# Hybrid short-conv and sparse-attention layer on 8 cores: warm-up, first transfers and the last squared rows are rearranged

## Chip, cores and metric

One Trainium2 chip, 8 cores, one program on all of them. Each core computes one block of 128 query rows of the layer. The time is the device time of the slowest core, in microseconds (us).

## What is computed

The reference normalises x (1024 x 1024) by rows, projects it once, and runs two groups side by side: a gated short convolution, and attention in which an indexer picks at most 256 keys for each query. Both are gated, projected, normalised and added to x.

```python
xn = rms_norm(x, norm_pre_g)
proj = einsum("bsd,dp->bsp", xn, w_in)      # h, B, C, z, q, k, v, z, q_idx, k_idx, w_idx
y_conv = short_conv_mixer(h, b_gate, c_gate, conv_w) * silu(z_conv)
score = einsum(w_idx, relu(q_idx . k_idx))  # 4 heads of 64; the top 256 admissible keys are kept
o = softmax attention of q on the kept keys, 8 heads of 64
x = x + rms_norm(concat(y_conv, y_attn) @ w_out, norm_post_g)
```

## The kernel before, in words

Every core needs K for all 1024 positions, the indexer's key (`ki`) for all, and V, and everything else for its own 128 rows. Products are made in float32 accuracy out of three fast products: each operand is split into a rounded part (`xh`, `whi`: ScalarE, ACT below, rounds) and a rest (`xl`, `wlo`: VectorE, DVE, for x; mostly GpSimd, POOL, for weights), and `three` multiplies high by high, low by high and high by low. TensorE (PE) runs one long list of such products of 512 columns.

The order on each engine is written out by hand, with semaphores between engines. All loads go through SyncE's queue (SP) in the order of the code: first `first_a`, which holds the gains, the first half of x's first block (512 columns), the first `ki` weights (64 columns) and K's first weights (256 columns); then the second half of x's first block, and so on, up to the rows of x (`rows[0]` to `rows[7]`), whose sums of squares ACT makes (`square_rows`).

The start: PE multiplies the identity `ident` by itself nine times (`WARM_UP`), each a pair of instructions in the records, then waits for `wi_lo`, `x_hi`, `first_hi` in turn. The first 16 products go over two halves of x with the `ki` weights and K's first two column blocks, then `k_second(0, 2)`, a third column block, follows.

The middle: `stdT` is the root of the eight sums of squares, `rstd` its reciprocal (DVE), and `norm_rows` spreads `rstd` over all columns by PE transposes. `rbc` is its copy by ACT, `scale_k` scales K by it. `logits(j)`, j from 0 to 7, makes the indexer's scores of one head and half; ACT applies relu in place, DVE adds it to `key` (`add_head`). Three banks are shared by the eight logits, so `logits(j)` from j = 3 on waits for `key_step`, the add of three steps before. `k_second(k, 3)` makes K's fourth column block. After `key` is ready, DVE and ACT search for each query's threshold over some 60 us, beside PE's work on q, V and the convolution.

## Time and profile before

| | |
|---|---|
| median of 3 runs | 189.27 us (189.27 to 189.63) |
| the profiled execution | 189.36 us |
| its span on the slowest core (core 5) | 187.6 us |
| spans of the 8 cores | 185.8 to 187.6 us |
| PE busy | 180.1 us, 96% of the span |
| DVE, ACT, POOL busy | 126.7, 128.2, 115.3 us |
| moved by DMA | 37.79 MB, mean 202 GB/s |

The span runs from the first to the last instruction of one core. The time of the execution is the slowest core's and about 1.8 us longer than its span (189.36 against 187.6).

### The profile page before, as it was taken

What the parts mean: (1) busy time and instruction counts of PE and PEld (TensorE: products, weight loads), DVE (VectorE), ACT (ScalarE), POOL (GpSimd) and SP (SyncE); (2) the same over time, 40 slices, a digit from 0 to 9 for tenths busy, and PEclk for the clock granted to TensorE, in tenths of its full rate; (3) what the DMA queues carried; (4) which work ended last, traced back from release to release, by engine and by line L of the source; (5) the groups of instructions that cost most, each with busy time, mean ns of one, the idle gap of its engine ahead of it and who ended that gap; (6) DMA issues with size and microseconds to landing.
All of it is one profiled execution on the core that took longest, in us unless ns stands there. A gap on an engine that the chain in (4) does not pass through costs nothing.

```text
span 187.6 us, 2865 instructions; the slowest of 8 cores (185.8 to 187.6 us)
## 1 busy us (share of the span) xinstructions
PE 180.1 (96%) x972; PEld 152.3 (81%) x972; DVE 126.7 (68%) x320; ACT 128.2 (68%) x227; POOL 115.3 (61%) x72
## 2 busy tenths in 40 slices
PE   6999999999899999999999999999999999999990
PEld 6888888898668888888888888998877878889970
DVE  0545820569779988758899978945167978696544
ACT  3566676456788678758687777539647889988460
POOL 1122200070593968769939999829993596899900
PEclk9999999999999999999999999999999999999997
DMA  6899999629999554554965339997546664793002
GB/s 175 226 296 344 326 321 289 241 54 267 297 303 225 144 205 147 117 112 54 340 141 127 157 107 328 307 270 249 193 127 234 208 171 176 221 300 145 0 3 112
DMA packets 13727, 37.79 MB, mean 202 GB/s; under 512 B 1792, under 2 KB 4352, under 8 KB 13712
## 3 DMA queue, kind: packets, MB, share of 16 engines
q1 hardware_dynamic: 13568, 37.34, 66.9%
q10 hardware_dynamic: 144, 0.26, 0.4%
q8 instruction: 8, 0.13, 0.3%
q14 instruction: 7, 0.06, 0.1%
HBM read 34.39 MB, written 0.52 MB: 186 GB/s over the span
## 4 chain that ended last, share of the span: by engine, by line
PE 95%; DVE 1%; issue 1%; ACT 1%; DVEq 0%; POOL 0%; ACTq 0%; POOLq 0%
PE banks L640 20%; PE banks L642 20%; PE banks L641 20%; PE banks L768 8%; PE banks L937 4%; PE banks L922 4%; PE banks L911 3%; PE banks L653 2%; PE banks L722 1%; PE banks L723 1%; PE banks L789 1%; PE banks L706 1%; PE banks L712 1%; PE banks L708 1%; PE banks L790 1%
## 5 line engine op out<-in xcount | busy, mean ns | idle before, releaser
L551 POOL TENSOR_TENSOR wlo<-wraw,whi 128x1024 fp32r<-128x1024 f32 x18 | 43.0, 2402 | 17.5 <-ACT whi L976 17.5
L640 PE MATMUL banks<-whi,xh 128*128 128x512 f32 x72 | 28.1, 390 | 0.0
L642 PE MATMUL banks<-whi,xl 128*128 128x512 f32 x72 | 28.0, 389 | 0.0
L641 PE MATMUL banks<-wlo,xh 128*128 128x512 f32 x72 | 28.0, 389 | 0.0
L976 ACT ACTIVATE whi<-wraw 128x1024 fp32r<-128x1024 f32 x20 | 20.8, 1052 | 6.5 <-DMA wraw<-units 6.5
L551 POOL TENSOR_TENSOR more_lo<-more_raw,more_hi 128x1024 fp32r<-128x1024 f32 x9 | 21.5, 2396 | 5.5 <-ACT more_hi L976 5.5
L640 PE MATMUL banks<-xh,whi 128*128 128x512 f32 x52 | 20.4, 393 | 0.0
L641 PE MATMUL banks<-xl,whi 128*128 128x512 f32 x52 | 20.3, 390 | 0.0
L642 PE MATMUL banks<-xh,wlo 128*128 128x512 f32 x52 | 20.3, 390 | 0.0
L1096 ACT ACTIVATE junk_low<-key,cand 128x512 bf16<-128x512 f32 (+1 forms) x16 | 13.3, 829 | 6.5 <-DVE cand L1337 4.8
L1096 ACT ACTIVATE junk_high<-key,cand 128x512 bf16<-128x512 int16 (+1 forms) x16 | 12.3, 771 | 5.6 <-DVE cand L1337 4.2
L642 PEld LDWEIGHTS banks<-whi,xl 128*128 128x128 f32 x72 | 13.5, 188 | 2.8
L641 PEld LDWEIGHTS banks<-wlo,xh 128*128 128x128 f32 x72 | 13.5, 188 | 2.8
L640 PEld LDWEIGHTS banks<-whi,xh 128*128 128x128 f32 x72 | 13.5, 188 | 2.7
L1178 DVE SCALAR_TENSOR_TENSOR xl<-xraw,first_a,xh 128x1024 fp32r<-128x1024 f32 (+1 forms) x9 | 9.7, 1099 | 7.4 <-ACT xh L988 7.4
L579 POOL TENSOR_TENSOR wlo<-wraw,whi 128x256 fp32r<-128x256 f32 (+1 forms) x2 | 3.7, 1880 | 17.7 <-ACT whi L1034 17.7
L1398 DVE TENSOR_TENSOR PT<-banks,PT 128x512 fp32r<-128x512 f32 x16 | 10.3, 685 | 4.6 <-ACT PT L1139 4.4
L573 POOL TENSOR_SCALAR KH<-Kf 128x1024 fp32r<-128x1024 f32 x4 | 11.1, 2778 | 3.0 <-DMA Kf<-rotG 3.0
L988 ACT ACTIVATE xh<-xraw,first_a 128x1024 fp32r<-128x1024 f32 (+1 forms) x9 | 8.6, 962 | 5.7 <-DMA xraw<-xT 3.9
L1386 DVE CUSTOM_DVE_ANT_0 Pr<-banks,bias 128x1024 f32<-128x1024 f32 x8 | 9.5, 1217 | 3.9 <-PE banks L911 3.9
L642 PEld LDWEIGHTS banks<-xh,wlo 128*128 128x128 f32 x52 | 9.8, 188 | 2.1
L640 PEld LDWEIGHTS banks<-xh,whi 128*128 128x128 f32 x52 | 9.8, 188 | 2.0
(236 smaller groups left out, 472.0 us busy)
## 6 DMA issues: line engine op xcount, KB each, us to landing
wraw<-units SPq DMA_DIRECT2D x24, 512.0 KB, 5.4
more_raw<-units SPq DMA_DIRECT2D x9, 512.0 KB, 5.2
rows<-x_rows SPq DMA_DIRECT2D x8, 512.0 KB, 16.4
xraw<-xT SPq DMA_DIRECT2D x6, 512.0 KB, 11.6
whi_raw<-units SPq DMA_DIRECT2D x4, 512.0 KB, 6.6
adm<-admit SPq DMA_DIRECT2D x2, 512.0 KB, 6.5
iqraw<-w_iq_tables SPq DMA_DIRECT2D x1, 532.0 KB, 20.3
iqraw<-w_iq SPq DMA_DIRECT2D x1, 520.0 KB, 19.2
```

Source lines behind the costliest of these rows:

```text
L551: g.tensor_tensor(unit_lo(n), unit_raw(n), unit_hi(n).bitcast(F32), ALU.subtract).then_inc(S["w_lo"], 1)
L573: g.tensor_scalar(KH[:, b, :], Kf[:, b, :], 1.0, None, ALU.mult).then_inc(S["k_hi"], 1)
L640: mm(acc, lh, rh, start=first, stop=False)
L641: mm(acc, lh, rl_, start=False, stop=False)
L642: return mm(acc, ll, rh, start=False, stop=last)
L768: i = mm(acc, unit_raw(n)[:, cols], xg[:, k, :], start=(k == 0 and cb % 2 == 0), stop=(k == KB - 1 and cb % 2 == 1), skip_group_check=True)
L976: A(unit_hi(n), unit_raw(n), ACT.Copy).then_inc(S["v_w_hi"] if n in V_UNITS else S["w_hi"], 1)
L988: A(xh[:, k, cols], raw, ACT.Copy, scale=gain[:, k:k + 1]).then_inc(S["x_hi"], 1)
L1096: A(junk_of(step)[:, cols], src, ACT.Sign, scale=-1.0, bias=cand[:], accum_out=below[:]).then_inc(S["below_ready"], 1)
L1178: V.scalar_tensor_tensor(xl[:, k, cols], raw, gain[:, k:k + 1], xh[:, k, cols].bitcast(F32), ALU.mult, ALU.subtract).then_inc(S["x_lo"], 1)
L1386: V.tensor_tensor_reduce(Pr[:, a % 3, :], banks[:, b0:b0 + 2, :].rearrange("p b s -> p (b s)"), bias[:], -SCALE, BIG, ALU.add, ALU.min, nm ...
L1398: V.tensor_tensor(PT[:, a % 2, part, 1, :], pb[2 + hf].rearrange("p (j s) -> p j s", s=P), PT[:, a % 2, part, 0, :].bitcast(F32), ALU.subt ...
```

## The change

PE's warm-up multiplies `ones`, which DVE now sets, and has seven products before and one behind the wait for `first_a`. `first_a` is split in two transfers: gains, x and `ki` weights, and then K's first 256 columns (`first_w`). Of x's first 512 columns ACT rounds 256 and DVE 256; the rounding of the first `ki` weights goes from DVE to POOL. `rows[6]` and `rows[7]` are issued ahead of the swap of `kk`, the last three squares and the root stand ahead of `qiH` on ACT, the reciprocal ahead of the rotated adds on DVE, and `k_second(0, 3)` and `k_second(1, 3)` are spread otherwise between the logits.

```diff
-WARM_UP = 9
+WARM_UP = 7, 1
+FIRST_X = slice(0, 2 * P)
...
-                sp.dma_start(first_a[:], t_in["first_a"]).then_inc(first_loaded[0], 16)
+                sp.dma_start(first_a[:, 0:W_A.start], t_in["first_a"]).then_inc(first_loaded[0], 16)
+                sp.dma_start(first_a[:, W_A], t_in["first_w"]).then_inc(S["first_w_loaded"], 16)
...
-                for t in (4, 5):
+                for t in range(4, TILES):
                     load_rows(t)
                 sp.wait_ge(S["ki_sum"], 2)
                 sp.dma_start(ks[0:RH, :], kk[RH:ROT, :]).then_inc(S["ki_swapped"], 16)
                 sp.dma_start(ks[RH:ROT, :], kk[0:RH, :]).then_inc(S["ki_swapped"], 16)
-                for t in (6, 7):
-                    load_rows(t)
...
-            g.memset(ones[:], 1.0)
...
+            pool.wait_ge(first_loaded[0], 16)
+            g.tensor_scalar(ki_part(0)[1], ki_part(0)[0], 1.0, None, ALU.mult).then_inc(S["wi_first"], 1)
...
-            pe.wait_ge(S["ident_ready"], 2)
-            for _ in range(WARM_UP):
-                mm(pb[7][:, 0:P], ident[:], ident[:], start=True, stop=True)
+            pe.wait_ge(S["ramp"], 1)
+            for n, times in enumerate(WARM_UP):
+                if n:
+                    pe.wait_ge(first_loaded[0], 16)
+                for _ in range(times):
+                    mm(pb[7][:, 0:P], ones[:], ones[:], start=True, stop=True)
...
+                if n == 0:
+                    pe.wait_ge(S["ramp"], 2)
                 pe.wait_ge(S["x_hi"], n + 1)
...
-            round_x(0, x_first[0], half[0])
+            round_x(0, x_first[0][:, FIRST_X], FIRST_X)
+            act.wait_ge(S["first_w_loaded"], 16)
             round_first(0)
...
             square_rows(4)
+            square_rows(5)
             act.wait_ge(S["iq_psum"], 1)
...
-            square_rows(5)
-            act.wait_ge(S["qiT_psum"], 1)
-            A(qiH[:].rearrange("p h s -> p (h s)"), pb[2], ACT.Copy).then_inc(S["qi_hi"], 1)
             for t in (6, 7):
                 square_rows(t)
             act.wait_ge(S["consts_ready"], 1)
             act.wait_ge(S["row_squares"], TILES)
             A(stdT[:], ssT[:], ACT.Sqrt, bias=eps[:], scale=1.0 / DM).then_inc(S["std_ready"], 1)
+            act.wait_ge(S["qiT_psum"], 1)
+            A(qiH[:].rearrange("p h s -> p (h s)"), pb[2], ACT.Copy).then_inc(S["qi_hi"], 1)
...
+            V.memset(ones[:], 1.0).then_inc(S["ramp"], 1)
             dve.wait_ge(first_loaded[0], 16)
-            V.tensor_scalar(ki_part(0)[1], ki_part(0)[0], 1.0, None, ALU.mult).then_inc(S["wi_first"], 1)
+            later = slice(FIRST_X.stop, HALF)
+            V.tensor_scalar(xh[:, 0, later], x_first[0][:, later], gain[:, 0:1], None, ALU.mult).then_inc(S["ramp"], 1)
             dve.wait_ge(S["wi_first"], 1)
             rest_of_ki(0)
```

On VectorE, at the start of the program, the order before is this (`wi` holds the `ki` weights, the name behind "waits" is a semaphore):

```order
1 L1182 TENSOR_SCALAR wi_126<-first_a 128x64 [waits first_loaded0]
2 L1170 TENSOR_TENSOR wi_126<-first_a,wi_126 128x64 [waits wi_first]
3 L1178 SCALAR_TENSOR_TENSOR xl<-first_a,xh 128x512 [waits x_hi]
4 L1175 TENSOR_TENSOR wlo<-first_a,whi 128x256 [waits first_hi]
5 L1178 SCALAR_TENSOR_TENSOR xl<-first_b,first_a,xh 128x512 [waits x_hi]
```

and in the changed kernel, with its own line numbers:

```order
1 L1192 MEMSET ones 128x128
2 L1195 TENSOR_SCALAR xh<-first_a 128x256 [waits first_loaded0]
3 L1181 TENSOR_TENSOR wi_126<-first_a,wi_126 128x64 [waits wi_first]
4 L1189 SCALAR_TENSOR_TENSOR xl<-first_a,xh 128x512 [waits ramp,x_hi]
5 L1186 TENSOR_TENSOR wlo<-first_a,whi 128x256 [waits first_hi]
```

The 64-column rounding has left VectorE, 256 columns of x have come in its place, and the 64-column rest behind it now waits for GpSimd.

On TensorE, between the third and the last of the logits, the order before is this (L789 and L790 are one of `logits`, L640 to L642 one half of a `k_second`, L817 spreads the reciprocals of the own rows):

```order
203 L817 MATMUL banks<-r_diag,ones 128x130 [waits r_built,rbc_ready]
204 L789 MATMUL banks<-kiH,qiH 128x512 [waits key_step]
205 L790 MATMUL banks<-kiH,qiL 128x512
206 L640 MATMUL banks<-xh,whi 128x512 [waits k_raw,w_lo]
207 L641 MATMUL banks<-xl,whi 128x512
208 L642 MATMUL banks<-xh,wlo 128x512
209 L789 MATMUL banks<-kiH,qiH 128x512 [waits key_step]
210 L790 MATMUL banks<-kiH,qiL 128x512
211 L789 MATMUL banks<-kiH,qiH 128x512 [waits key_step]
```

and in the changed kernel:

```order
204 L825 MATMUL banks<-r_diag,ones 128x130 [waits r_built,rbc_ready]
205 L642 MATMUL banks<-xh,whi 128x512 [waits k_raw,w_lo]
206 L643 MATMUL banks<-xl,whi 128x512
207 L644 MATMUL banks<-xh,wlo 128x512
208 L796 MATMUL banks<-kiH,qiH 128x512 [waits key_step]
209 L797 MATMUL banks<-kiH,qiL 128x512
210 L796 MATMUL banks<-kiH,qiH 128x512 [waits key_step]
211 L797 MATMUL banks<-kiH,qiL 128x512
212 L642 MATMUL banks<-xh,whi 128x512 [waits k_raw,w_lo]
213 L643 MATMUL banks<-xl,whi 128x512
214 L644 MATMUL banks<-xh,wlo 128x512
215 L796 MATMUL banks<-kiH,qiH 128x512 [waits key_step]
```

One half of `k_second(0, 3)` has moved from behind `logits(4)` to ahead of it, the other from behind `logits(6)` to ahead of it, and half a `k_second(1, 3)` now stands between `logits(6)` and `logits(7)`.

## Rows read from the trace of the kernel before

**Rows 1.** The page: its first line, and of part 4 the chain by engine.

```profile
span 187.6 us, 2865 instructions; the slowest of 8 cores (185.8 to 187.6 us)
...
PE 95%; DVE 1%; issue 1%; ACT 1%; DVEq 0%; POOL 0%; ACTq 0%; POOLq 0%
```

**Rows 2.** Timeline of PE, core 5: start, duration, instruction, [idle before].

```profile
1.52 4.21 PE L653 MATMUL banks<-ident 128*128 128x128 f32 x18 [1.52 <-POOL ident L546]
5.38 0.77 PE L680 MATMUL banks<-xh,wi 128*128 128x512 f32 x1
...
7.89 0.63 PE L690 MATMUL banks<-xh,wlo 128*128 128x512 f32 x2
8.36 0.39 PE L680 MATMUL banks<-xh,wi 128*128 128x512 f32 x1
```

**Rows 3.** Timeline of PE, core 1.

```profile
1.52 3.69 PE L653 MATMUL banks<-ident 128*128 128x128 f32 x18 [1.52 <-POOL ident L546]
5.64 0.47 PE L680 MATMUL banks<-xh,wi 128*128 128x512 f32 x1 [0.43 <-ACT xh L988]
...
47.92 0.62 PE L781 MATMUL banks<-ident,rstd 128*128 128x128 f32 x4 [0.73 <-issue]
```

**Rows 4.** Timeline of all engines, core 5, the first 6 us.

```profile
0.72 0.20 POOL L541 MEMSET ident<- 128x128 f32 x1 [0.29 <-POOLq L1524]
...
4.46 0.72 ACT L988 ACTIVATE xh<-first_a 128x512 fp32r<-128x512 f32 x1 [2.45 <-DMA first_a<-first_a]
4.69 0.23 DVE L1170 TENSOR_TENSOR wi<-first_a,wi 128x64 fp32r<-128x64 f32 x1
...
5.09 0.40 ACT L985 ACTIVATE whi<-first_a 128x256 fp32r<-128x256 f32 x1
```

**Rows 5.** Windows, core 5: busy by engine, PEclk, DMA share, GB/s.

```profile
3.00:4.00 1.00, 1.00 (x6) 1.00 (x6) 0.00 (x0) 0.00 (x0) 0.00 (x0) 1.00 1.02 343
```

**Rows 6.** Timeline of POOL, core 5, around 51 us.

```profile
50.67 0.60 POOL L590 TENSOR_SCALAR r_diag<-ident,rstd 128x128 f32<-128x128 f32 x1
51.26 0.30 POOL L591 TENSOR_SCALAR r_diag<-ident,rstd 128x2 f32<-128x2 f32 x1
```

**Rows 7.** Timeline of DVE and POOL, core 3.

```profile
6.35 0.75 DVE L1178 SCALAR_TENSOR_TENSOR xl<-first_b,first_a,xh 128x512 fp32r<-128x512 f32 x1 [0.60 <-ACT xh L988]
...
6.71 0.99 POOL L554 TENSOR_TENSOR wlo<-wraw,whi 128x256 fp32r<-128x256 f32 x1 [5.24 <-ACT whi L1001]
```

**Rows 8.** Timeline of POOL, core 5, the same instruction.

```profile
7.05 0.73 POOL L554 TENSOR_TENSOR wlo<-wraw,whi 128x256 fp32r<-128x256 f32 x1 [5.59 <-ACT whi L1001]
```

**Rows 9.** Timeline of ACT, core 5, 44 to 48 us.

```profile
44.58 0.60 ACT L1041 ACTIVATE qiH<-banks 128x512 fp32r<-128x512 f32 x1 [1.51 <-PE banks L796]
...
46.55 1.06 ACT L992 ACTIVATE rows<-rows 128x1024 f32<-128x1024 f32 x1 [0.34 <-DMA rows<-x_rows]
...
47.80 0.30 ACT L1046 ACTIVATE stdT<-ssT,eps 128x8 f32<-128x8 f32 x1
```

**Rows 10.** Timeline of DVE, core 5, 43 to 48 us.

```profile
43.64 1.22 DVE L1231 TENSOR_TENSOR ks<-ks,rotS 16x1024 f32<-16x1024 f32 x1
...
48.20 0.20 DVE L1246 RECIPROCAL rstd<-stdT 128x8 f32<-128x8 f32 x1 [0.75 <-ACT stdT L1046]
```

**Rows 11.** Timeline of PE, core 5, 47 to 59 us.

```profile
47.61 0.39 PE L642 MATMUL banks<-xh,wlo 128*128 128x512 f32 x1
48.51 0.62 PE L781 MATMUL banks<-ident,rstd 128*128 128x128 f32 x4 [0.51 <-issue]
...
53.51 0.38 PE L817 MATMUL banks<-r_diag,ones 128*128 128x130 f32 x2
54.22 0.50 PE L789 MATMUL banks<-kiH,qiH 128*128 128x512 f32 x1 [0.33 <-DVE key L1261]
...
55.67 0.50 PE L789 MATMUL banks<-kiH,qiH 128*128 128x512 f32 x1
...
58.05 0.39 PE L640 MATMUL banks<-xh,whi 128*128 128x512 f32 x1
```

More of the change, by code:

```diff
@@ L281, in build @@
         names = """ki_tables_loaded tables_loaded xg_loaded xo_loaded adm_loaded adm2_loaded taps_loaded xr_loaded gP_loaded
-            wi_first ki_swapped stored consts_ready ident_ready x_hi x_lo wi_hi wi_lo iqw_hi iqw_lo
+            wi_first ramp first_w_loaded ki_swapped stored consts_ready ident_ready x_hi x_lo wi_hi wi_lo iqw_hi iqw_lo
             w_hi w_lo zc_lo v_w_hi xg_ready row_squares first_hi first_lo std_ready rstd_ready
@@ L793, in _ @@
             k_second(3, 2)
+            pe.wait_ge(S["ident_ready"], 2)
             pe.wait_ge(S["iq_rope"], 6)
@@ L817, in _ @@
             mm(pb[7][:, 0:OWN], ones[:], r_diag[:], start=True, stop=True).then_inc(S["r_psum"], 1)
+            k_second(0, 3, (0,))
             logits(4)
-            k_second(0, 3, (0,))
             logits(5)
+            k_second(0, 3, (1,))
             logits(6)
-            k_second(0, 3, (1,))
+            k_second(1, 3, (0,))
             logits(7)
-            for k in (1, 2, 3):
+            k_second(1, 3, (1,))
+            for k in (2, 3):
                 k_second(k, 3)
@@ L1185, in _ @@
             dve.wait_ge(S["x_hi"], 1)
+            dve.wait_ge(S["ramp"], 2)
             rest_of_x(0, x_first[0], half[0])
@@ L1231, in _ @@
             V.tensor_tensor(ks[0:ROT, :], ks[0:ROT, :], rotS[0:ROT, :], ALU.mult).then_inc(S["ki_rope"], 1)
-            dve.wait_ge(S["ki_rope"], 2)
             def add_rotated(n):
@@ L1238, in round_key @@
                 V.tensor_scalar(kiH[0:HD, half[n]], kk[0:HD, half[n]], 1.0, None, ALU.mult).then_inc(S["ki_hi"], 1)
+            dve.wait_ge(S["std_ready"], 1)
+            V.reciprocal(rstd[:], stdT[:]).then_inc(S["rstd_ready"], 1)
+            dve.wait_ge(S["ki_rope"], 2)
             add_rotated(0)
@@ L1244, in _ @@
             add_rotated(1)
-            dve.wait_ge(S["std_ready"], 1)
-            V.reciprocal(rstd[:], stdT[:]).then_inc(S["rstd_ready"], 1)
             round_key(1)
@@ L1493 @@
         "w_iq": np.ascontiguousarray(w_iq[:, IQ_HALVES[0]]),
+        "first_w": np.ascontiguousarray(first_unit[:, 0:FIRST]),
         "first_rest": np.ascontiguousarray(first_unit[:, 2 * FIRST:]),
@@ L1517 @@
             "admit": np.concatenate([np.full((P, behind), REFUSE, np.float32), admit[r, 0:r.stop]], axis=1),
-            "first_a": np.ascontiguousarray(np.concatenate([gains, mine[0][:, 0:HALF], ki_weights[0], first_unit[:, 0:FIRST]], axis=1)),
+            "first_a": np.ascontiguousarray(np.concatenate([gains, mine[0][:, 0:HALF], ki_weights[0]], axis=1)),
             "x_first": np.ascontiguousarray(mine[0][:, HALF:SEQ]),
```

## The prediction, made before the run

> **What bounds the kernel now.** I read first the chain of work that ended last: 95% of it is TensorE [rows 1], so only time in which PE does nothing, or works at its lower clock, can be won. Then the cores: their spans differ by almost 2 us (185.8 to 187.6 [rows 1]) though all run the same list. PE's timeline says where. On core 5 a 512-column product takes 0.77 us at 5.38 and 0.39 us at 8.36 [rows 2]; on core 1 it takes 0.47 at 5.64 already, and its 18 warm-up records took 3.69 us instead of 4.21 [rows 3]. Next the stalls: PE starts nothing between 47.84 (47.61 + 0.23) and 48.51 on core 5, 0.67 us, where it waits for `rstd` [rows 11]; on core 1 the row gives 0.73 behind the last product's end, where core 5's gives 0.51, so 0.9 in all [rows 3, 11]. Last, from L817 at 53.51 to 58.05, 4.54 us hold 14 products of 0.23 (3.2) and L817's pair (0.24): 1.1 us of waits for `key_step` and of restarts [rows 11].
>
> **The change, part by part.**
>
> *Warm-up on ones.* PE starts now when POOL has built the identity, 1.52 [rows 2]. POOL's own first memset starts at 0.72 and takes 0.20 [rows 4]; DVE is free at the same barrier, so PE should start at about 0.95, 0.57 sooner. Bounds: 0.4 (a slow first DVE instruction) to 0.65. Core 5's 18 records take (5.38 - 1.52) / 18 = 0.214 each, so seven products (14 records) last 3.0 to 3.1 us, to about 4.1, and the eighth 0.45 to 0.6 more.
>
> *`first_a` 128 KB shorter.* ACT, which waited for it, starts at 4.46 on core 5 [rows 4]. At the 343 GB/s of the window [rows 5], 131 thousand bytes are 0.38 us; at the two thirds of that rate which hold while the queue starts, 0.55. I take 0.45, bounds 0.1 and 0.7. One more issue of 0.45 us on SP stands ahead of all later loads, but these queue for data, not for issue: it costs nothing as long as bytes are waiting, and up to 0.45 on the next loads if not.
>
> *Rounding on three engines.* Before, the first real product waits for ACT's 0.72 [rows 4] and begins 0.92 after the landing on core 5 (4.46 to 5.38), with the warm-up's end falling there too; core 1's row names ACT as what it waited for [rows 3]. Afterwards ACT needs 0.40 for 256 columns, as L985 [rows 4], DVE hardly more (its 64-column operation took 0.23), and POOL, for 64 columns, between L591's 0.30 and L590's 0.60 [rows 6], by the straight line 0.45. The 64-column rest, 0.23 [rows 4], comes behind POOL. So 0.05 + 0.45 + 0.03 + 0.23 + 0.1 = 0.86 after landing: POOL's 64 columns have taken the place of ACT's 512 and this part alone gains nothing. It can lose: L554 takes 0.73 alone [rows 8] and 0.99 on core 3, where DVE's L1178 was under way, and ends 0.60 after that one's end [rows 7]. One engine held the other. If DVE's x-rounding does this to POOL, 0.25 is added and the sum is 1.1. I take 0.95, bounds 0.8 and 1.15: about as before.
>
> The Trainium skill (SBUF — State Buffer, shared port pair) has this as an exclusive lock, taken also by a `tensor_scalar` of VectorE in its two-port mode: whichever of it and the GpSimd operation starts first blocks the other to its end. By the page the two operations that start at this landing exclude each other, the first product comes 1.1 after landing, and the gain of the start falls by some 0.1. The trace agrees for a two-input operation (0.99 against 0.73); for a one-input one no row shows it.
>
> *First product and clock together.* The first product comes 0.45 - 0.03, about 0.4 us sooner. The products before the rise cost 0.427 against 0.23, so if the product start moves by a and the rise by b, the end moves by 0.53a + 0.47b. If the rise moves with the warm-up's start (b about 0.5), core 5 gains 0.53 x 0.4 + 0.47 x 0.5 = **0.45 us**; a core that is fast already gains a, 0.4. Bounds 0.1 and 0.8 with the rise as assumed; the other case is a rival below. The cover for x's next block is PE's own work on the first one, 16 products; where its loads come late on a fast core, that core's gain ends there, but it isn't the slowest.
>
> *Rows 6 and 7 sooner, root and reciprocal moved.* Before, SP issues them behind its wait for `ki_sum` and the swap of `kk`, ACT waits 0.34 for the last, and the root starts at 47.80, behind `qiH` [rows 9]; the reciprocal is done at 48.40 [rows 10] and PE follows at 48.51. Afterwards the loads stand right behind row 5's, ahead of that wait, and ACT squares row 5 before 42. ACT then squares 6 and 7 from 42 on, two times 1.2 us, root at 44.3 to 44.6, and `qiH` follows at its old 44.6 (it waits for PE there [rows 9]). The reciprocal comes behind L1231, which ends at 44.86 [rows 10], so about 45.1. PE asks at 47.84: 2.7 us of slack, **0.67 us** gone on core 5 and 0.9 on core 1. DVE's later steps are 0.2 late by the reciprocal and earlier by the 0.75 it waited. The swap of `kk` on SP now queues behind 1 MB (3 us at 343 GB/s); it is issued once `ki_sum` is there, ahead of the products of `iq`, and used at 43.64 [rows 10], so it should still be in time. Bounds of the part: 0.2 to 0.7 on core 5.
>
> *K products between logits.* Half a `k_second` (0.68) goes ahead of `logits(4)`, whose wait of 0.47 it fills. But `logits(5)` waits for an add that hangs on ACT's and DVE's chain, and there the 0.68 is missing: L789 at 55.67 stays, the stall moves from 54.2 to 54.9-55.7. Counted through to the same amount of PE work, the stalls are 0.9 instead of 1.1: **0.2 us**, bounds -0.1 and 0.5. The price is `logits(6)` and `(7)` 0.4 later, so `key` is later by 0.4 against PE; the search that follows ends some us before PE needs it.
>
> *Sum.* Core 5: 0.45 + 0.67 + 0.2 = 1.3, core 1: 0.4 + 0.9 + 0.2 = 1.5 from a lower start. The slowest core stays core 5's like: 189.36 - 1.3 = **188.1 us**. The profiled execution lies 0.09 above the median, so against 189.27 that is 0.6% less.
>
> **Rivals.** Within 0.2% (0.38 us) a measurement of this kernel can hardly tell a change.
>
> *A. The holes keep the clock low (slower).* Before, PE's warm-up ran without a hole into the first product on all cores whose data were there. Now it has one from 4.1 to the landing on late cores (core 1's first product started at 5.64 [rows 3], which by the same 0.92 is a landing at 4.7, now about 4.3), and on all cores one between the eighth product (ended 0.45 to 0.6 after landing) and the first real one (0.86 to 1.1 after): 0.2 to 0.8 us of rest in just the stretch in which the clock is to rise. If on one core of eight the rise comes as much as 3 us later than now, that core pays 0.47 x 3 = 1.4 us and gives back the gain: 189.5, and with four us 190.0. It decides from 2.8 us on (1.3 / 0.47), and is slower by over 0.2% from 3.6 us on. For it: the rise differs by 3 us between cores that do the same; against it: core 1 had a hole of 0.43 before its first product and had its clock.
>
> The Trainium skill (TensorE: Matmul & The Clock Gate, Part 1) says that the default state is throttled and sustained activity releases it, at a point that varies from run to run. By it, a stretch with holes may be refused, and the worst of eight cores is what counts: 189.5 to 190. The trace agrees that the point varies (before 5.2 to about 7.7); whether holes shift it, no row shows.
>
> *B. The start gains nothing by data.* If `first_a` lands only 0.1 sooner and POOL and DVE exclude each other, a is below 0; only the clock's 0.2 stays: 0.2 + 0.67 + 0.2 = 1.1, so 188.3 to 188.5.
>
> *C. A new wait takes the place of `rstd`'s.* If the `kk` swap behind 1 MB lands after 45, DVE's reciprocal stands behind L1231 and PE waits as before: the gain is 0.65, 188.7.
>
> **From cases to numbers.** Forecast 188.1 (187.6 to 188.6 by the bounds of its terms): 0.42. B 0.13. C 0.07, half of it within 0.2% when the start is poor as well. A 0.38: 0.24 slower by over 0.2%, 0.14 a rise that is late by about 3 us and cancels the rest. Faster 0.58, within 0.2% 0.18, slower 0.24. Range 187.6 to 189.8: it leaves out the far end of A and the best start.
>
> **What the changed profile would show.** PE's warm-up starts at 0.95; `first_a`'s first user starts near 4.0; the first 512-column product comes 0.9 to 1.1 after it, behind POOL's `wi`; POOL's duration there (0.45 alone, 0.7 blocked) tells the lock. The product durations of all eight cores tell A: 0.7 to 0.8 us beyond 8 us on any core is A. The hole before L788 (norm_rows) is gone. A stall of 0.8 stands before the second L796 behind L825. I am wrong if the first product is not sooner, if a core is at the low clock beyond 8 us, or if PE meets a wait on x's second block that it has not now.

## The result and the profile after

The changed kernel takes **188.60 us** (median of 13 runs) where the kernel before takes 189.63 beside it on the same chip; the ratio is **0.9965**, 95% interval 0.9949 to 0.9981. The ratios and core spans, here and below, leave out executions in which a whole die ran at a lower clock, the medians do not. The changed kernel was measured again later with three other kernels: 0.9971 (0.9943 to 0.9999). So the change is worth 0.3%, 0.55 to 0.66 us, half of the 1.2 us that I forecast. The profiled execution took 188.74 us. Its page:

```profile
span 186.9 us, 2864 instructions; the slowest of 8 cores (185.9 to 186.9 us)
...
PE 90%; DMA 3%; ACT 2%; DVE 1%; issue 1%; SPq 0%; DVEq 0%; ACTq 0%
...
PE banks L642 20%; PE banks L644 20%; PE banks L643 20%; PE banks L775 8%; PE banks L947 4%; PE banks L932 4%; PE banks L921 3%; DMA first_b<-x_first 3%; PE banks L730 1%; PE banks L729 1%; PE banks L719 1%; PE banks L715 1%; PE banks L713 1%; PE banks L796 1%; PE banks L797 1%; ACT banks L1065 1%
```

Against [rows 1]: the slowest core is 0.7 us shorter, and the chain, which was 95% PE, now has 3% of a transfer in it, `first_b<-x_first`, the second half of x's first block. The timeline of PE on core 7, the slowest now, shows where (start, duration, instruction, idle before and what ended it):

```profile
1.04 3.78 PE L658 MATMUL banks<-ones 128*128 128x128 f32 x16 [1.04 <-DVE ones L1192]
4.66 0.71 PE L687 MATMUL banks<-xh,wi 128*128 128x512 f32 x1
...
6.36 0.61 PE L697 MATMUL banks<-xh,wlo 128*128 128x512 f32 x2
7.94 0.50 PE L687 MATMUL banks<-xh,wi 128*128 128x512 f32 x1 [0.96 <-ACT xh L998]
...
9.99 0.39 PE L642 MATMUL banks<-xh,whi 128*128 128x512 f32 x1
```

The warm-up starts at 1.04 instead of 1.52 and the first 512-column product at 4.66 instead of 5.38 [rows 2]. But the second L687, the first product on x's second half, waits 0.96 us for ACT. The row at 9.99 is the first product of `k_second(0, 2)`; I use its start below as the end of the start phase. In the trace before it stood at 10.19 on core 5. The two profiles differ less than this pair of cores says: over the eight cores it stands at 8.88 to 10.19 before, 9.50 on average, and at 9.36 to 10.08 after, 9.76 on average. ACT's timeline on the same core names what is late:

```profile
3.77 0.51 ACT L998 ACTIVATE xh<-first_a 128x256 fp32r<-128x256 f32 x1 [1.76 <-DMA first_a<-first_a]
...
7.17 0.72 ACT L998 ACTIVATE xh<-first_b,first_a 128x512 fp32r<-128x512 f32 x1 [2.59 <-DMA first_b<-x_first]
```

ACT rounds the first 256 columns at 3.77 and then waits 2.59 us for x's second half. The DMA issues of core 7 over the first 8 us, of before and then of the changed kernel (KB, median us from issue to landing):

```profile
first_a<-first_a SPq DMA_DIRECT2D x1, 420.0 KB, 3.1
first_b<-x_first SPq DMA_DIRECT2D x1, 256.0 KB, 4.7
```

```profile
first_b<-x_first SPq DMA_DIRECT2D x1, 256.0 KB, 5.5
...
first_a<-first_w SPq DMA_DIRECT2D x1, 128.0 KB, 2.7
```

Issued at 1.63 instead of 1.18 and 0.8 us longer under way, x's second half lands at 7.1 instead of 5.9. The chain of work that ended last begins with it (start, duration):

```profile
1.63 5.51 DMA first_b<-x_first
```

Over the eight cores of the two profiles `first_a` lands at 3.94 instead of 4.39 on average, x's second half at 6.63 instead of 5.71. On the six cores of the changed kernel where it lands after 6.5, `k_second(0, 2)` begins 2.83 to 2.86 us behind it: what PE or the first data won earlier on those cores doesn't count any more.

DVE and POOL on core 7 at the landing of `first_a`, DVE's rows first:

```profile
0.82 0.17 DVE L1192 MEMSET ones<- 128x128 f32 x1 [0.82 <-PEq L1539]
3.77 0.35 DVE L1195 TENSOR_SCALAR xh<-first_a 128x256 fp32r<-128x256 f32 x1 [2.78 <-DMA first_a<-first_a]
4.38 0.23 DVE L1181 TENSOR_TENSOR wi<-first_a,wi 128x64 fp32r<-128x64 f32 x1 [0.26 <-POOL wi L549]
```

```profile
3.82 0.53 POOL L549 TENSOR_SCALAR wi<-first_a 128x64 fp32r<-128x64 f32 x1 [2.36 <-DMA first_a<-first_a]
```

POOL's 64 columns take 0.53 us, and DVE waits 0.26 for them; the first product comes 0.9 after the landing, as forecast. The Trainium skill (SBUF — State Buffer, shared port pair) has a VectorE operation in its two-port mode and a GpSimd operation exclude each other: the one that starts first blocks the other to its end. If that held for this pair, POOL, 0.05 behind DVE's 0.35, would have ended at about 0.75 rather than 0.53: the trace shows at most 0.08 over my 0.45, so these two did not block each other.

The middle, core 7 (PE), then ACT's root and DVE's reciprocal on core 5:

```profile
47.38 0.39 PE L644 MATMUL banks<-xh,wlo 128*128 128x512 f32 x1
47.61 0.60 PE L788 MATMUL banks<-ident,rstd 128*128 128x128 f32 x4
...
53.77 0.39 PE L797 MATMUL banks<-kiH,qiL 128*128 128x512 f32 x1
54.77 0.50 PE L796 MATMUL banks<-kiH,qiH 128*128 128x512 f32 x1 [0.61 <-DVE key L1278]
```

```profile
43.66 0.30 ACT L1055 ACTIVATE stdT<-ssT,eps 128x8 f32<-128x8 f32 x1
```

```profile
44.23 0.18 DVE L1254 RECIPROCAL rstd<-stdT 128x8 f32<-128x8 f32 x1
```

The hole before `norm_rows(0)` [rows 3, 11] is gone on all cores, the reciprocal is done 3 us before PE asks, and the stall of 0.77 (54.77 - 53.77 - 0.23) stands before the second L796, both as forecast.

**Where the time went, slowest core against slowest core.** In us, from the start to `k_second(0, 2)`, from there to the last product's start, and from that to the span's end: before (core 5) 10.19 + 171.97 + 5.40; after (core 7) 9.99 + 171.10 + 5.85. The middle brought the forecast 0.87, the start 0.20 of its 0.45, and 0.45 came on at the end. One pair of cores is a small sample. Over all eight cores the three parts changed by +0.26 (start), -0.62 (middle) and +0.22 (end), and in the profile of changed_again below the end is only 0.06 longer. That last term sits behind the last store's issue; the issues in the last us, core 5 of before and core 7 of the changed kernel:

```profile
out<-oS SPq DMA_DIRECT2D x1, 256.0 KB, 2.1
```

```profile
out<-oS SPq DMA_DIRECT2D x1, 256.0 KB, 2.5
```

It takes 2.5 on four cores of the changed kernel and 2.1 on the other four.

### The profile page after: what moved, and what is told of

Read it like the earlier page. It is cut to its first block, busy times and chain, and to the rows that moved or that the text cites. A ratio compares the mean times of both kernels' runs of the same rounds, so it can differ in the third digit from the quotient of the medians.

```text
span 186.9 us, 2864 instructions; the slowest of 8 cores (185.9 to 186.9 us)
## 1 busy us (share of the span) xinstructions
PE 178.8 (96%) x970; PEld 151.3 (81%) x970; DVE 127.3 (68%) x321; ACT 127.8 (68%) x227; POOL 115.9 (62%) x72
## 4 chain that ended last, share of the span: by engine, by line
PE 90%; DMA 3%; ACT 2%; DVE 1%; issue 1%; SPq 0%; DVEq 0%; ACTq 0%
PE banks L642 20%; PE banks L644 20%; PE banks L643 20%; PE banks L775 8%; PE banks L947 4%; PE banks L932 4%; PE banks L921 3%; DMA first_b<-x_first 3%; PE banks L730 1%; PE banks L729 1%; PE banks L719 1%; PE banks L715 1%; PE banks L713 1%; PE banks L796 1%; PE banks L797 1%; ACT banks L1065 1%
## 5 line engine op out<-in xcount | busy, mean ns | idle before, releaser
L642 PE MATMUL banks<-whi,xh 128*128 128x512 f32 x72 | 28.1, 391 | 0.0
L642 PE MATMUL banks<-xh,whi 128*128 128x512 f32 x52 | 20.5, 395 | 0.0
L642 PEld LDWEIGHTS banks<-whi,xh 128*128 128x128 f32 x72 | 13.5, 188 | 2.8
L643 PEld LDWEIGHTS banks<-xl,whi 128*128 128x128 f32 x52 | 9.8, 188 | 1.9
L642 PEld LDWEIGHTS banks<-xh,whi 128*128 128x128 f32 x52 | 9.8, 188 | 1.9
```

The lines of the kernel that those rows point to most:

```text
L642: mm(acc, lh, rh, start=first, stop=False)
L643: mm(acc, lh, rl_, start=False, stop=False)
```

## Experiments

Every run lists the span of each core, so besides the ratio the table has the mean over all core spans of a kernel's runs, the mean of each run's slowest core, and the share of core spans above 187.3 us. The first row is the kernel before beside the first four experiments. The kernel before has a mean span of 186.70 beside changed_again, middle_again, start_alone and ki_first, and 186.63 beside eight_one, two_by_rows and middle_ones. Where no ratio stands, only two runs of before can be set beside the kernel (mean span 186.74), and the spans are to be compared. two_by_rows has two runs alone.

| kernel | median us | ratio (95%) | mean span | mean slowest | above 187.3 |
|---|---|---|---|---|---|
| before | 189.07 | | 186.65 | 187.37 | 7% |
| changed | 188.60 | 0.9965 (0.9949 to 0.9981) | 186.32 | 186.81 | 0 |
| changed_again | 188.94 | 0.9971 (0.9943 to 0.9999) | 186.30 | 187.04 | 4% |
| middle_alone | 188.54 | 0.9982 (0.9953 to 1.0011) | 186.22 | 187.02 | 2% |
| middle_again | 188.62 | 0.9981 (0.9950 to 1.0011) | 186.21 | 187.13 | 3% |
| start_alone | 189.46 | 1.0012 (0.9988 to 1.0037) | 186.90 | 187.69 | 15% |
| logits_undone | 188.85 | | 186.53 | 187.05 | 0 |
| one_transfer | 190.00 | 1.0048 (1.0031 to 1.0066) | 186.58 | 188.17 | 36% |
| w_on_act | 190.14 | 1.0053 (1.0034 to 1.0073) | 186.59 | 188.25 | 35% |
| w_third | 190.55 | 1.0084 (1.0055 to 1.0114) | 187.34 | 188.88 | 48% |
| ki_first | 189.87 | 1.0013 (0.9984 to 1.0041) | 186.65 | 187.83 | 19% |
| seven_only | 189.20 | | 186.58 | 187.48 | 15% |
| eight_one | 188.57 | 0.9977 (0.9966 to 0.9988) | 186.32 | 186.81 | 0 |
| join_ten | 189.09 | | 186.39 | 187.30 | 5% |
| split_ten | 189.51 | | 186.72 | 187.78 | 25% |
| two_by_rows | 190.27 | 1.0068 (1.0042 to 1.0093) | 187.31 | 188.45 | 31% |
| middle_ones | 189.16 | 0.9997 (0.9972 to 1.0022) | 186.33 | 187.43 | 8% |

### The halves of the change

**middle_alone**, and once more as **middle_again**: before, with only the hunks of the middle.

```diff
-                for t in (4, 5):
+                for t in range(4, TILES):
...
-                for t in (6, 7):
-                    load_rows(t)
...
-            logits(4)
             k_second(0, 3, (0,))
+            logits(4)
```

> The start of before with the changed middle: rows 6 and 7 sooner, root and reciprocal moved, K products between the logits. Theory 1 (the start's gain was eaten by a wait for the second half of x's first block): the middle gives what it gave in the changed kernel, 0.5 us for the hole before norm_rows and 0.2 for the logits, so 0.7 us or 0.996 of before, hardly other than the changed kernel (0.9965); a spread of the slowest core's start like before's, with the start of k_second(0, 2) up to 10.2 us. Theory 2 (the start gained its 0.45 us and the middle gave less than forecast): 0.999 to 0.998 of before. Theory 3 (the final store, 0.4 us later on four cores in the changed kernel's profile, comes with the middle or is chance): the time from the last product to the span's end tells, 5.4 on all cores or 5.8 on some.

> Before's start with the changed middle once more. Theory X (the changed start gained nothing, since the late second half of x sets when k_second(0, 2) begins): as fast as the changed kernel, the mean of all core spans within 0.15 us of its mean. Rival (the start gained part of its 0.45 us): the changed kernel's mean is 0.2 us or more below this one's.

**start_alone**: the changed kernel with exactly those hunks taken back.

> The changed start with the middle of before. Theory X: no gain, 0.999 to 1.001 of before; and since cores no longer start early, the hole before norm_rows is what it was, 0.25 to 0.9 us. Rival (start worth its 0.45 us): 0.9975.

**changed_again**: the changed kernel, unedited.

> The changed kernel once more, beside the next three on one chip. 0.9965 of before, with no core's span above 187.3 us; the start of k_second(0, 2) is the landing of x's second half plus 2.85 us on the cores where that lands after 6.5.

The middle alone can't be told from the whole change: its mean span is 0.1 us lower, twice, its mean slowest core 0.1 to 0.2 higher, and the intervals of the ratios overlap. The start alone is no gain (1.0012), its mean span 0.2 higher than before's, and the interval leaves out the 0.9976 that 0.45 us would be. So the late second half of x takes the start's gain (theory X), and the start's 0.45 isn't there. In start_alone's profile the start phase does end a little sooner, at 9.39 on average and 10.00 at most, against 9.50 and 10.19 before. But its slowest core is core 3, for another reason, the hole before `norm_rows` (PE):

```profile
47.23 0.39 PE L646 MATMUL banks<-xh,wlo 128*128 128x512 f32 x1
49.02 0.62 PE L790 MATMUL banks<-ident,rstd 128*128 128x128 f32 x4 [1.41 <-issue]
```

1.56 us (49.02 - 47.23 - 0.23), where core 3 of before had 0.22. ACT on that core waits for row 7:

```profile
47.07 1.06 ACT L1002 ACTIVATE rows<-rows 128x1024 f32<-128x1024 f32 x1 [1.21 <-DMA rows<-x_rows]
```

Row 7 comes at a time that the start doesn't set. It isn't the early cores that wait longest for it: core 3 began `k_second(0, 2)` at 9.84, and core 6, at 8.79, has a hole of 0.24. Over the eight cores the holes are 0.22 to 1.56, 0.47 on average, in start_alone and 0.22 to 0.89, 0.45 on average, in before.

**logits_undone**: the changed kernel with logits and K's products in before's order.

```diff
-            k_second(0, 3, (0,))
             logits(4)
+            k_second(0, 3, (0,))
             logits(5)
```

> The changed kernel with the logits and K's products in the order of before. The constant from k_second(0, 2) to the last product should grow by the 0.20 us that I read from the two traces (171.10 to 171.30), ratio 0.9975 against 0.9965. If the reorder is worth nothing once the other edits are there (the stall before the logits' last products hangs on ACT and DVE): 0.9965 and a constant of 171.1.

The lowest stretch from `k_second(0, 2)` to the last product is 171.24 us in its profile and 171.10 in the changed kernel's; the mean span is 0.21 higher, on a chip where before's is 0.09 higher. The reorder is worth 0.1 to 0.2 us; 0.2 was forecast.

### What delays x's second half

**one_transfer**: K's first columns in `first_a` again.

```diff
-                sp.dma_start(first_a[:, 0:W_A.start], t_in["first_a"]).then_inc(first_loaded[0], 16)
-                sp.dma_start(first_a[:, W_A], t_in["first_w"]).then_inc(S["first_w_loaded"], 16)
+                sp.dma_start(first_a[:], t_in["first_a"]).then_inc(first_loaded[0], 16)
```

> The changed kernel with K's first columns back in first_a, so that one issue and one transfer less stand ahead of x's second half. Theory 1: x's second half lands about 0.9 us sooner, near 5.9 on average instead of 6.8, the stall before the second 512-column product of the ki weights (0.5 to 1.1 us on five cores) is gone, first_a lands 0.45 later (4.4 on average instead of 3.95), the first product with it. The slowest core's start gains the warm-up's part alone, 0.1 to 0.3: ratio 0.994 to 0.996, equal to or a little better than the changed kernel. Theory 2 (the clock's rise is what costs, and the split is innocent): the wait may go, but the slowest core reaches k_second(0, 2) no sooner than 10.0 us; ratio 0.997.

**w_on_act**: `first_w` issued by ACT (at 0.76 us), x's second half again second on SP.

```diff
-                sp.dma_start(first_a[:, W_A], t_in["first_w"]).then_inc(S["first_w_loaded"], 16)
...
             nc.scalar.preload_act_table(ACT.Sqrt)
+            nc.scalar.dma_start(first_a[:, W_A], t_in["first_w"]).then_inc(S["first_w_loaded"], 16)
```

> The changed kernel with the transfer of K's first columns issued by ACT, behind its table load, on ACT's own queue; x's second half is SP's second transfer again. Theory 1 (what stands ahead of x's second half on SP's queue delays it): first_a still lands near 3.95 on average, x's second half near 5.9 instead of 6.8, K's first columns by 4.5 to 5.0, and the start gains its forecast 0.45 us: 188.9 to 188.5 where before takes 189.6, ratio 0.992 to 0.995. Rival (not the place in the queue but the shared rate between 4 and 6.5 us delays x): x lands no sooner than 6.5, ratio 0.9965 as in the changed kernel.

**w_third**: x's second half first, then K's first columns.

```diff
                 sp.dma_start(first_a[:, 0:W_A.start], t_in["first_a"]).then_inc(first_loaded[0], 16)
-                sp.dma_start(first_a[:, W_A], t_in["first_w"]).then_inc(S["first_w_loaded"], 16)
                 sp.dma_start(first_b[:, X_B], t_in["x_first"]).then_inc(first_loaded[1], 16)
+                sp.dma_start(first_a[:, W_A], t_in["first_w"]).then_inc(S["first_w_loaded"], 16)
```

> The changed kernel with the two transfers behind first_a swapped: x's second half first, then K's first columns. Theory 1: x's second half lands near 5.9 instead of 6.8, but K's first columns, 128 KB behind it, near 6.2 instead of 4.4, and PE, which needs them for its second product, waits there about 1 us: slower than the changed kernel by 0.3 to 0.8 us, ratio 0.998 to 1.001. If packets of the two transfers run side by side on the 16 engines, both land within 0.3 us of each other at about 6, with the same wait on PE.

**two_by_rows**: join_ten (below) with `first_a` in two transfers of 64 rows: one issue more, no row and no byte more.

```diff
-                sp.dma_start(first_a[:], t_in["first_a"]).then_inc(first_loaded[0], 16)
+                sp.dma_start(first_a[0:HD, :], t_in["first_a"][0:HD, :]).then_inc(first_loaded[0], 16)
+                sp.dma_start(first_a[HD:P, :], t_in["first_a"][HD:P, :]).then_inc(first_loaded[0], 16)
```

> join_ten (K's first columns in first_a, ten warm-up products on ones) with first_a fetched in two transfers of 64 rows each: as many rows of as many bytes ahead of x's second half as in before, but one issue more. If the issue slot delays x's second half (issued at 1.63 instead of 1.18): it lands at 6.4 to 6.7 on average, as in the changed kernel. If it is the 128 additional rows of 1 KB that K's first columns make as a transfer of their own: it lands where it did in before, one_transfer and join_ten, at 5.6 to 5.9.

Mean landing over the eight cores of each profile, in the order of issue:

| kernel | 1st (0.72) | 2nd (1.18) | 3rd (1.63) |
|---|---|---|---|
| before | `first_a` 420 KB, 4.39 | x 256 KB, 5.71 | `third_early` 128 KB, 6.39 |
| one_transfer | `first_a` 420 KB, 4.30 | x 256 KB, 5.70 | `third_early` 128 KB, 6.48 |
| changed | `first_a` 292 KB, 3.94 | K's columns 128 KB, 4.23 | x 256 KB, 6.63 |
| w_third | `first_a` 292 KB, 3.90 | x 256 KB, 4.75 | K's columns 128 KB, 5.84 |
| two_by_rows | 64 rows 210 KB, 4.03 | 64 rows 210 KB, 5.34 | x 256 KB, 6.84 |

x comes at 5.7 as second behind 420 KB and at 6.6 to 6.8 as third behind the same 420 KB, whether the extra transfer adds 128 rows of 1 KB or none: for x it is the place in the queue, not the number of rows. But an extra issue has no fixed price: w_third has the same three transfers as the changed kernel, with x ahead of K's columns, and all 676 KB are there at 5.84, against 6.63 in the changed kernel and 5.71 in before's two transfers. `first_a` in two halves is complete 1.04 us later than in one (5.34 against join_ten's 4.30). The Trainium skill (DMA: Bandwidth & Descriptors, Rules for kernel authors) advises against two transfers to disjoint halves of the partitions, since both run over the same engines; this run agrees, at 1.04 us. That x's place costs so much goes with a gap in the stream that all profiles have: x as third transfer falls into it, in w_third x as second is through before it. The windows of core 5, before and then after (busy by engine, granted clock, DMA share, GB/s; the clock reads 1.00 in all four although products take 0.427 us there, so I take the clock from the products):

```profile
4.00:5.00 1.00, 1.00 (x7) 1.00 (x6) 0.42 (x2) 0.54 (x1) 0.00 (x0) 1.00 1.39 226
5.00:6.00 1.00, 1.00 (x6) 0.90 (x6) 0.79 (x2) 1.00 (x3) 0.00 (x0) 1.00 0.52 89
```

```profile
4.00:5.00 1.00, 0.92 (x5) 0.62 (x4) 0.66 (x3) 0.81 (x2) 0.53 (x1) 1.00 0.92 171
5.00:6.00 1.00, 1.00 (x3) 0.81 (x4) 0.91 (x2) 0.43 (x1) 0.00 (x0) 1.00 0.96 144
```

After 343 GB/s from 3 to 4 us [rows 5] the stream falls to 89 between 5 and 6 in before as well, and in the changed kernel it is thin from 4 on. In before x's second half was through by then; now it stands in it. Why the stream thins there, no run tells.

w_on_act takes the extra place away (x at 5.96), but with K's columns under way beside it `first_a` lands at 4.51 instead of 3.94, and K's columns 0.2 behind it, on every core.

In one_transfer, w_on_act and w_third the wait for x was gone or small as theory 1 said, and yet all three were 0.5 to 0.8% slower than before: here my expectation failed, by something worse than the wait.

### The clock that comes late

PE on core 7 of one_transfer:

```profile
4.60 0.80 PE L657 MATMUL banks<-ones 128*128 128x128 f32 x2 [0.20 <-DMA first_a<-first_a]
5.48 0.80 PE L686 MATMUL banks<-xh,wi 128*128 128x512 f32 x1
6.07 1.05 PE L689 MATMUL banks<-xh,whi 128*128 128x512 f32 x2
...
10.34 0.53 PE L691 MATMUL banks<-xl,wi 128*128 128x512 f32 x1
...
11.61 0.39 PE L641 MATMUL banks<-xh,whi 128*128 128x512 f32 x1
```

Fourteen records of warm-up end at about 4.2, `first_a` lands at 4.56, and the ten 512-column products from 6.07 to 10.34 take 0.427 us each; the higher clock comes at 10.6, 3 us later than on any core of before. `k_second(0, 2)` begins at 11.61. In the eight-core profiles 3 cores of one_transfer, 4 of w_on_act, 2 of w_third and 3 of two_by_rows get the higher clock only after 8 us, none of before's. Two more of w_third have it, lose it at about 8 and get it back after 11. The worst is core 4 of w_third, where PE waits for K's columns behind its first product:

```profile
4.83 0.50 PE L687 MATMUL banks<-xh,wi 128*128 128x512 f32 x1
7.30 0.73 PE L690 MATMUL banks<-xh,whi 128*128 128x512 f32 x2 [1.98 <-ACT whi L995]
7.87 0.40 PE L692 MATMUL banks<-xl,wi 128*128 128x512 f32 x1
...
8.92 1.05 PE L697 MATMUL banks<-xh,wlo 128*128 128x512 f32 x2
...
12.44 0.39 PE L642 MATMUL banks<-xh,whi 128*128 128x512 f32 x1
```

It had the higher clock when it went on at 7.30 (0.24 from the product at 7.87 to the next), lost it at 8.1 and had it back at 11.6. This is rival A of the prediction, in the neighbours of the changed kernel though hardly in the kernel itself. Before's own start isn't free of it either. Core 4 of middle_again, whose `first_a` landed at 5.41, behind the end of the warm-up on `ident`:

```profile
1.52 4.21 PE L651 MATMUL banks<-ident 128*128 128x128 f32 x18 [1.52 <-POOL ident L544]
6.29 0.77 PE L678 MATMUL banks<-xh,wi 128*128 128x512 f32 x1 [0.56 <-ACT xh L988]
...
12.08 0.39 PE L638 MATMUL banks<-xh,whi 128*128 128x512 f32 x1
```

Its clock came at 10.7, and its span is 188.6, 2.2 us above the next core's. Four runs fill or widen the rest, the time between the warm-up's end and the first real product in which PE does nothing:

**seven_only** (`WARM_UP = 7,`), **join_ten** (one_transfer with `WARM_UP = 10,`), **split_ten** (the changed kernel with `WARM_UP = 10,`) and **eight_one**.

```diff
-WARM_UP = 7, 1
+WARM_UP = 8, 1
```

> The changed kernel without the eighth product behind the first data: seven products on ones, to 4.2 us, then rest until the first real product (4.5 to 5.5 us). Theory H: the rest grows by some 0.5 us on every core, and as in one_transfer (36% of core spans above 187.3 us, none in the changed kernel) part of the cores get their clock 2 to 3 us later; ratio 1.003 to 1.010. Rival (the eighth product does nothing but delay the first real one): first products up to 0.1 sooner on early cores, ratio 0.996 as in the changed kernel.

> K's first columns in first_a again (as in one_transfer) and ten warm-up products on ones without a wait for data, so that PE is busy from 1.04 to 5.3 us without a hole. Theory H (in one_transfer a third of the cores ended 1.5 to 2.5 us late because PE rested between the seventh product's end at 4.2 and the data, and the higher clock came at 9 to 10.6 us): no core's clock rises after 8 us, the spans fall back to 185.5 to 186.7, ratio 0.992 to 0.996. Rival (the later and longer first transfer costs by itself, not the hole): cores at 187.5 and more stay, ratio about 1.004 as in one_transfer.

> The changed kernel with ten products on ones and no wait for data: PE is busy from 1.04 to 5.3 us, so first products that came at 4.5 to 5.0 come at 5.3, where before's stood. Theory X (x's second half, landing at 6.6 on average, is what ends the wait on the slowest cores anyhow): what the earlier first product brought is lost without harm, since the stall before the second ki product shrinks by the same amount: core spans like the changed kernel's or up to 0.2 more, ratio 0.995 to 0.998. If the earlier first product was worth its 0.4 us: 0.2% slower than the changed kernel, 0.999.

> The changed kernel with eight products on ones and one behind the data. Theory H (cores whose first_a comes after 4.2 leave PE resting and get their clock late, as core 0 of changed_again at 9.05): PE is busy to 4.6, so no core's clock rises after 8 us and the worst core of a run comes down from 187.0 to 186.8; the first real product is 0.1 to 0.2 later, which x's second half hides. Ratio 0.995 to 0.997. Rival (the later first product counts, or the late clocks are not from the rest): 0.9975 or more.

Without the eighth product behind the data PE rests from 4.2 to the first real one; core 4 of seven_only:

```profile
5.01 0.80 PE L687 MATMUL banks<-xh,wi 128*128 128x512 f32 x1 [0.61 <-DVE wi L1181]
...
9.65 0.39 PE L692 MATMUL banks<-xl,wi 128*128 128x512 f32 x1
...
10.81 0.39 PE L642 MATMUL banks<-xh,whi 128*128 128x512 f32 x1
```

Three of its eight cores get the clock at 8.8 to 9.4. With ten products and no rest, in join_ten and split_ten, the latest of 16 cores has it at 7.1. eight_one ends up with the changed kernel's spans and none above 187.3 in 11 runs; changed_again had one in its profile (core 0, `first_a` at 4.43, clock at 9.05). So theory H holds: it is the rest between the warm-up's end and late data. two_by_rows shows it from the other side: it has ten products too, but its data are complete at 5.34 on average, its first real product comes at 5.8 to 6.8, and three of its cores get their clock at 10.2 to 10.6. The Trainium skill (TensorE: Matmul & The Clock Gate, Part 1) has the low clock as the state at rest, which activity releases, at a point that differs between runs; the runs agree. On the late cores of one_transfer and seven_only the rests between 4.2 us and the first product add up to 0.6 to 0.9 us (core 7 above: 4.19 to 4.60 and 5.19 to 5.48, 0.7 in all); others with the same rests had their clock at 5.2 (core 4 of one_transfer). So a rest makes a late clock likelier and doesn't decide it.

The two kernels with ten products are no faster for it. In split_ten x's late half takes the start (core 7: 7.11 + 2.84 = 9.95), and in both some cores, two of join_ten and three of split_ten, meet a wait of 0.5 to 0.9 us at 80 us, here core 5 of join_ten (PE's weight load):

```profile
80.17 0.19 PEld L641 LDWEIGHTS banks<-whi,xh 128*128 128x128 f32 x1 [1.19 <-POOL wlo L552]
```

behind it stand POOL's split and ACT's rounding of a weight unit, which waited for its transfer until 76.59. The earliest cores are not the ones that wait: core 4 of join_ten began `k_second(0, 2)` at 8.88 and has no such wait, core 5 began at 9.19.

### Two attempts at a better start

**ki_first**: w_third's order of transfers, and PE's ki products on both halves of x ahead of all that need K's columns (ACT and DVE in that order too).

```diff
             for n in range(2):
...
                 mm(ki_bank(n), wi2[:, 0, :], xh[:, 0, cols], start=True, stop=False)
+                pe.wait_ge(S["x_lo"], n + 1)
+                mm(ki_bank(n), wi2[:, 0, :], xl[:, 0, cols], start=False, stop=False)
+            pe.wait_ge(S["first_hi"], 1)
+            for n in range(2):
...
```

> The changed kernel with x's second half as second transfer and K's first columns third, and PE's first products in another order: ki on x's first half, ki on its second, and then all products that need K's first columns. ACT and DVE round in that order too. Theory X: x's second half lands near 4.8, K's first columns near 5.9 instead of 4.2; PE has four products of 0.43 for the time between, and the floor (landing of x's second half plus 2.85 us, 10.1 on the slowest cores) is gone. k_second(0, 2) begins at 9.0 to 9.7 us, mean core span 0.2 to 0.4 lower than the changed kernel's, ratio 0.994 to 0.996. Rival (theory H strikes: PE waits 0.3 us for the rest of x behind its first product and for the columns behind its fourth, and part of the cores get their clock 2 to 3 us later): spans of 187.5 and more, ratio 1.003 to 1.008 as in w_third.

K's columns land at 6.26 on average and up to 7.19, and four products do not last that long. Core 4:

```profile
7.68 1.03 PE L692 MATMUL banks<-xh,whi 128*128 128x512 f32 x2 [1.03 <-ACT whi L995]
...
12.12 0.39 PE L642 MATMUL banks<-xh,whi 128*128 128x512 f32 x1
```

The floor (the time before which `k_second(0, 2)` can't begin) now hangs on K's columns instead of x, and behind the rest of 1.03 that core lost its clock (0.43 a product again). The rival was right in kind, though the ratio is 1.0013 and not 1.003 or more.

**middle_ones**: middle_alone with a warm-up on ones.

```diff
-WARM_UP = 9
+WARM_UP = 10
...
-            pe.wait_ge(S["ident_ready"], 2)
+            pe.wait_ge(S["ramp"], 1)
...
-                mm(pb[7][:, 0:P], ident[:], ident[:], start=True, stop=True)
+                mm(pb[7][:, 0:P], ones[:], ones[:], start=True, stop=True)
```

> middle_alone with a warm-up of ten products on ones from 1.04 to 5.3 us in place of nine on the identity from 1.52 to 5.3; first_a, x and their rounding are those of before, and x's second half lands near 5.7. Theory: the rise of the clock comes earlier by up to the 0.48 us, x sets no floor, so the mean core span is 0.1 to 0.25 lower than middle_alone's (186.21) and the ratio 0.995 to 0.998, the best so far. Rival (a core that is ready sooner meets weights that are not there, as two cores of join_ten did at 80 us for 0.9 us): mean span as middle_alone's or 0.1 above, ratio 0.998 to 1.000.

Its start phase ends at 9.45 on average (9.64 in middle_alone, 9.72 in middle_again), yet its mean span is 0.1 higher: three cores stood at 80 us for 0.4 to 0.8. That is the rival's result, but not its reason: the longest of these waits is on core 7, which was the last to begin `k_second(0, 2)` (10.00). What makes the weights late there, no run tells. No version tried beats both kernels beyond doubt; middle_alone and eight_one equal the changed one.

## Why the prediction was half right

Forecast was 1.2 us, measured 0.55 to 0.66. In each item the step of the prediction comes first, and behind it what was measured.

*Warm-up at 0.95, 0.57 sooner.* 1.04, 0.48 sooner; the DVE memset started 0.10 later than POOL's.

*`first_a` 0.45 sooner.* 0.45 on average (4.39 to 3.94).

*First product 0.95 behind the landing, POOL 0.45 to 0.7.* 0.9, with POOL at 0.53; average 5.48 to 4.87.

*"One more SP issue costs nothing as long as bytes are waiting, and up to 0.45 on the next loads if not", and "the cover for x's next block is PE's own work on the first one".* **These two steps failed.** Bytes were waiting, and the next load came 0.9 us later on average, 1.4 on core 3 (5.57 to 6.98). Sixteen products are the work on both halves of x's first block; ahead of its second half stand only eight; I asked when the next block comes and not when the second half does. On core 7 they are over at 6.8, and the half is rounded at 7.9. I had seen that a fast core's gain could end there and let it go with "it isn't the slowest core"; the wait made the fast core the slowest. With it the formula 0.53a + 0.47b lost its object: a was 0.6 and b 0.2 on average, but on six cores the start phase is x's landing plus 2.85 us. The 0.45 became 0.20 between the slowest cores, a start phase 0.26 longer on the average of eight, and nothing by start_alone. A wait on x was the last of the signs that I had named for being wrong.

*The hole before `norm_rows`, 0.67, and the logits, 0.2.* 171.97 to 171.10 from `k_second(0, 2)` to the last product, slowest to slowest: 0.87, the forecast sum. **This agreement is partly luck, and the term was sized too high.** 0.67 was the hole of core 5; over the eight cores of before it is 0.22 to 0.89, 0.45 on average, and with 0.1 to 0.2 of the logits that makes the 0.63 by which the stretch is shorter on average in middle_alone (171.75 to 171.12). In mean span the middle is worth 0.43 and 0.49 in the two measurements; in the profile of the first the start phase is 0.14 and the end 0.06 longer than in before's, which is the rest of the 0.63. In the same measure the whole change is worth 0.40 (changed_again against before), no more than its middle.

*The end of the span.* No step of mine touched it, and 0.45 came on. Over the profiles the stretch behind the last product's start is 5.35 to 5.64 in all kernels without `first_w` as an input of its own, and 5.38 to 5.92 in those with it, at the same instructions; only the landing of the last store differs (2.1 and 2.5 us above). In the changed kernel's two profiles it is 5.66 and 5.50 on average, 5.44 in before's. Whether this comes from the placing of the data or is chance stays open.

*Rival A (clock held low by holes).* Not in the changed kernel's first profile (latest rise 6.9, before 7.6), once in its second (core 0, 9.05, another of my signs), and on 3 or 4 of the 8 cores of its neighbours. The mechanism was right in them. *Rival B* (188.3 to 188.5, the start gains only the clock's 0.2) came nearer than the forecast, for another reason: the data came early enough, the next data did not. *Rival C* did not occur.

## What to carry to other kernels

Put a transfer in front of a queue that feeds a busy engine and look at who lands behind it, not only at who lands sooner: the next load's landing plus the fixed work behind it is a floor, and it should be computed for each core, the early ones above all. A warm-up should run without a rest into the first real product for the latest data seen: a short rest kept some cores 3 us longer at the low clock, and the slowest core is what is timed. Before a gain at the start is counted, the later waits have to be looked at: in middle_ones three cores stood 0.4 to 0.8 us at 80 us. And a wait read on one core is that core's: the 0.67 of core 5 was 0.45 on average.

## What the runs showed of the hardware

- The third transfer of SP's queue landed at 5.8 to 6.8 us on average in the five kernels of the table, with 128 or 256 KB in it and 420 to 676 KB ahead of it; between 5 and 6 us the stream of core 5 moved 89 GB/s after 343.
- Rests of PE of 0.6 to 0.9 us in all around the first data went with a rise of its clock at 8.8 to 10.7 us on some cores, where the first profiles of the two kernels have it at 3.9 to 7.6. In w_third 2.5 us with one product in them (4.83 to 7.30) were followed by a fall to the low level at 8.1 that lasted to 11.6; in ki_first a rest of 1.03 ended at 7.68 and the clock fell at 7.9.
- The last 256 KB store took 2.0 to 2.2 us from issue to landing on the cores of before, and in the changed kernel 2.1 on four cores and 2.5 on the other four, with the same instructions around it.
